# A three-product down projection in the experts' loop, with the x transposes one block ahead

### What is the reference?

```python
def expert_block(args):
    tok, w, e = args
    xb = h_pad[tok]
    y = (jax.nn.silu(xb @ w_gate[e]) * (xb @ w_up[e])) @ w_down[e]
    return y * w[:, None].astype(y.dtype)
```

### What was edited?

The down weights of an expert are split too, in two pieces, by ScalarE (high) and VectorE (low, over the raw weights); the transposed input of the down projection is split in the same way. `down` then makes three float32r products where it made one in float32. `turn_x` stands after `turn_h` and takes block b+3 instead of b+2, and the gathers, the copies and the index copies of the rows stand one block further ahead. Buffers move with it. Of four pieces of the gate and up split, ScalarE makes one ahead of the output copy (two before), VectorE one (none before). The diff, cut to its core:

```diff
+        hs_b = [bias_t[:, 3072:3072 + F], gate_row[:, 0:F]]
+        hsT_hi = parts("hsT_hi", 36992, 2 * F)
+        hsT_lo = nc.alloc_sbuf_tensor_at("hsT_lo", [P, 2 * F], F32R, offset=gate_at + 4 * F)[:, :]
+        dn_lo = parts("dn_lo", NGU * GU, NDN * DN)
+        dn_hi = parts("dn_hi", 32768, 2 * DN)
...
 
         def turn_h(pe, b, par):
             pe.wait_ge(s["hs_ready"], b + 2)
-            pe.wait_ge(s["hsT_ev"], b + 1)
+            pe.wait_ge(s["hsT_lo_ready"], b + 1)
             for k in range(KF):
-                mm = pe.transpose(ps[7][:, P * k:P * k + P], hs2[par][:, P * k:P * k + P], ident)
+                mm = pe.transpose(ps[7][:, P * k:P * k + P], hs_b[par][:, P * k:P * k + P], ident)
             mm.then_inc(s["hsT_done"], 1)
 
         def down(pe, b, par, e):
-            pe.wait_ge(s["dn_here"], e + 1)
-            pe.wait_ge(s["hsT_ev"], b + 2)
+            pe.wait_ge(s["dn_lo_ready"], DN_PIECES * e + DN_PIECES)
+            pe.wait_ge(s["hsT_lo_ready"], b + 2)
             pe.wait_ge(s["y_evA"], b + 1)
             pe.wait_ge(s["y_evD"], b + 1)
             for n in range(2):
                 for k in range(KF):
-                    mm = pe.matmul(ps[4 + n][:, :], hsT2[par][:, P * k:P * k + P], dn_cols(e, k, n), start=(k == 0), stop=(k == KF - 1))
+                    cols = slice(F * par + P * k, F * par + P * k + P)
+                    hi, lo = dn_cols(dn_hi, 2, e, k, n), dn_cols(dn_lo, NDN, e, k, n)
+                    for i, (hp, wp) in enumerate(((hsT_hi, hi), (hsT_hi, lo), (hsT_lo, hi))):
+                        mm = pe.matmul(ps[4 + n][:, :], hp[:, cols], wp, start=(k == 0 and i == 0), stop=(k == KF - 1 and i == 2))
             mm.then_inc(s["y_done"], 1)
 
         def gu_cols(w, e, k):
             return w[:, bass.ds((e % 2) * GU + k * F, KD * F + F)].rearrange("p (a f) -> p a f", f=F)[:, ::KD, :]
 
-        def dn_cols(e, k, n):
-            return raw_dn[:, bass.ds((e % NDN) * DN + (k * D + 512 * n), 512)]
+        def dn_cols(w, ring, e, k, n):
+            return w[:, bass.ds((e % ring) * DN + (k * D + 512 * n), 512)]
 
         def first_block(eng, b, e, e_before, split, pieces):
...
                 dve.tensor_tensor(w_lo[:, bass.ds((e % 2) * GU + j * PIECE, PIECE)], raw_gu[:, bass.ds((e % NGU) * GU + j * PIECE, PIECE)],
                                   w_hi[:, bass.ds((e % 2) * GU + j * PIECE, PIECE)], ALU.subtract).then_inc(s["w_lo_ready"], 1)
 
+        def dn_split_hi(act, b, e, pieces):
+
+            act.wait_ge(s["dn_here"], e + 1)
+            for j in pieces:
+                act.activation(dn_hi[:, bass.ds((e % 2) * DN + j * DN_PIECE, DN_PIECE)], raw_dn[:, bass.ds((e % NDN) * DN + j * DN_PIECE, DN_PIECE)],
+                               ACT.Copy).then_inc(s["dn_hi_ready"], 1)
+
+        def dn_split_lo(dve, b, e, pieces):
+            for j in pieces:
+                dve.wait_ge(s["dn_hi_ready"], DN_PIECES * e + (1 + j))
+                dve.tensor_tensor(dn_lo[:, bass.ds((e % NDN) * DN + j * DN_PIECE, DN_PIECE)], raw_dn[:, bass.ds((e % NDN) * DN + j * DN_PIECE, DN_PIECE)],
+                                  dn_hi[:, bass.ds((e % 2) * DN + j * DN_PIECE, DN_PIECE)], ALU.subtract).then_inc(s["dn_lo_ready"], 1)
+
         def rms_act(act, count, t, src):
 
             act.activation(hr[t % 2], src, ACT.Square, accum_out=st[:, t:t + 1]).then_inc(s["ssq_ready"], 1)
...
 
         def copy_hT(act, b, par):
             act.wait_ge(s["hsT_done"], b + 2)
-            act.activation(hsT2[par], ps[7][:, 0:F], ACT.Copy).then_inc(s["hsT_ev"], 1)
+            if not (isinstance(b, int) and b < 2):
+                act.wait_ge(s["y_done"], b - 1)
+            act.activation(hsT_hi[:, F * par:F * par + F], ps[7][:, 0:F], ACT.Copy).then_inc(s["hsT_hi_ready"], 1)
 
         def store_acc(act, j):
...
                 dve.tensor_tensor(x_lo[:, D * par + 512 * j:D * par + 512 * j + 512], ps[j][:, :],
                                   x_hi[:, D * par + 512 * j:D * par + 512 * j + 512], ALU.subtract).then_inc(s["xT_lo"], 1)
 
+        def copy_hT_lo(dve, b, par):
+
+            dve.wait_ge(s["hsT_hi_ready"], b + 1)
+            dve.tensor_tensor(hsT_lo[:, F * par:F * par + F], ps[7][:, 0:F], hsT_hi[:, F * par:F * par + F], ALU.subtract).then_inc(s["hsT_lo_ready"], 1)
+
         def weigh(dve, b, u, e):
 
             par = u % 2
             dve.wait_ge(s["silu_ready"], b + 1)
             if not (isinstance(b, int) and b == 0):
                 dve.wait_ge(s["hsT_done"], b)
-            dve.scalar_tensor_tensor(out=hs2[par].rearrange("p (k q) -> p q k", k=KF), in0=silu2[par].rearrange("p (q k) -> p q k", k=KF),
+            dve.scalar_tensor_tensor(out=hs_b[par].rearrange("p (k q) -> p q k", k=KF), in0=silu2[par].rearrange("p (q k) -> p q k", k=KF),
                                      scalar=rows_in[u][:, bass.ds(D + e, 1)], in1=ps[2 + par][:, F:2 * F].rearrange("p (q k) -> p q k", k=KF),
                                      op0=ALU.mult, op1=ALU.mult).then_inc(s["hs_ready"], 1)
...
             pool.wait_ge(s["tab_ready"], 3)
             nblk = pool.value_load(end_i[0:1, EXP - 1:EXP], min_val=0, max_val=MAXBLK)
 
+            gather(pool, 4, 0, last_token)
+
             def body(b, u):
                 named, returns = idx_s[:, u % 2:u % 2 + 1], pool.to_reg(b + 1)
 
-                gather(pool, b + 4, u, last_token)
+                gather(pool, b + 5, (u + 1) % 4, last_token)
 
                 copied, before = pool.to_reg(b + 2), pool.to_reg(16 * b)
                 pool.wait_ge(s["acc_first"], 16 * NT // 2)
...
             turn_x(pe, 1, 1)
             gate_up(pe, 0, 0, 0)
             turn_h(pe, 0, 0)
+            turn_x(pe, 2, 2)
             gate_up(pe, 1, 1, expert_of(pe, 1))
 
             def body(b, u):
-                turn_x(pe, b + 2, (u + 2) % 4)
                 down(pe, b, u % 2, expert_of(pe, b))
                 turn_h(pe, b + 1, (u + 1) % 2)
+                turn_x(pe, b + 3, (u + 3) % 4)
                 gate_up(pe, b + 2, u % 2, expert_of(pe, b + 2))
 
             all_blocks(pe, nblk, body)
...
             store_acc(act, NT - 1)
             act.wait_ge(s["tab_ready"], 3)
             nblk = act.value_load(end_i[0:1, EXP - 1:EXP], min_val=0, max_val=MAXBLK)
-            act.sem_inc(s["hsT_ev"], 1)
             act.sem_inc(s["y_evA"], 1)
             copy_xT_act(act, 0, 0)
             act.wait_ge(s["acc_out"], 16 * NT // 2)
...
             first_block(act, 1, e1, 0, split_hi, range(PIECES))
             copy_xT_act(act, 1, 1)
             silu_act(act, 0, 0)
+            act.wait_ge(s["tok_w_out"], 16)
+            first_block(act, 0, 0, None, dn_split_hi, range(DN_PIECES))
             copy_hT(act, 0, 0)
+            first_block(act, 1, e1, 0, dn_split_hi, range(DN_PIECES))
+            copy_xT_act(act, 2, 0)
             first_block(act, 2, expert_of(act, 2), e1, split_hi, range(PIECES))
 
             def body(b, u):
                 silu_act(act, b + 1, (u + 1) % 2)
-                e, e_before = expert_of(act, b + 3), expert_of(act, b + 2)
-                copy_xT_act(act, b + 2, u % 2)
-                first_block(act, b + 3, e, e_before, split_hi, (0, 1))
+                e, e_before, e_last = expert_of(act, b + 3), expert_of(act, b + 2), expert_of(act, b + 1)
+                first_block(act, b + 3, e, e_before, split_hi, (0,))
                 act.wait_ge(s["y_done"], b + 1)
                 if not (isinstance(b, int) and b < 2):
                     act.wait_ge(s["y_out"], 16 * b - 16)
                 act.activation(y_sb[u % 2][:, 0:512], ps[4][:, :], ACT.Copy).then_inc(s["y_evA"], 1)
                 copy_hT(act, b + 1, (u + 1) % 2)
-                first_block(act, b + 3, e, e_before, split_hi, (2, 3))
+                copy_xT_act(act, b + 3, (u + 1) % 2)
+                first_block(act, b + 3, e, e_before, split_hi, (1, 2, 3))
+                first_block(act, b + 2, e_before, e_last, dn_split_hi, range(DN_PIECES))
 
             all_blocks(act, nblk, body)
...
 
             nblk = dve.value_load(end_i[0:1, EXP - 1:EXP], min_val=0, max_val=MAXBLK)
             dve.sem_inc(s["hs_ready"], 1)
+            dve.sem_inc(s["hsT_lo_ready"], 1)
             dve.sem_inc(s["y_evD"], 1)
             copy_xT_dve(dve, 0, 0)
             e1 = expert_of(dve, 1)
             first_block(dve, 1, e1, 0, split_lo, range(PIECES))
             copy_xT_dve(dve, 1, 1)
             weigh(dve, 0, 0, 0)
+            first_block(dve, 0, 0, None, dn_split_lo, range(DN_PIECES))
+            copy_hT_lo(dve, 0, 0)
+            first_block(dve, 1, e1, 0, dn_split_lo, range(DN_PIECES))
+            next_rows(dve, 4, 0)
+            copy_xT_dve(dve, 2, 0)
             first_block(dve, 2, expert_of(dve, 2), e1, split_lo, range(PIECES))
 
             def body(b, u):
-                weigh(dve, b + 1, (u + 1) % 4, expert_of(dve, b + 1))
-                next_rows(dve, b + 4, u)
-                copy_xT_dve(dve, b + 2, u % 2)
```

(21 more changed lines are left out.)

### Where does the old version spend its time?

One profiled execution on the slowest core, in us unless ns is written; L12 is line 12 of the kernel. 1 busy time (PEld: TensorE's weight loads), 2 busy tenths in 40 slices (PEclk: granted clock), 3 DMA queues, 4 the chain that ended last, 5 costly groups with the idle time before them and its releaser, 6 DMA issues.

```text
span 1853.2 us, 28900 instructions
## 1 busy us (share of the span) xinstructions
PE 1788.0 (96%) x7675; PEld 1260.8 (68%) x7676; DVE 1035.9 (56%) x1847; ACT 710.1 (38%) x1240; POOL 271.8 (15%) x210
## 2 busy tenths in 40 slices
PE   6999998999999999899899999999999999999998
PEld 5788865687888645445567667677676676776675
DVE  5389668676322125555455667645465565576553
ACT  5212347514311112100344556444444454465442
POOL 0000000000000000000122232233322222222232
PEclk9999989999999999999999999999999999999999
DMA  4211111011141211510487889977777888789973
GB/s 156 91 46 46 40 29 41 7 52 35 51 153 51 105 73 57 204 40 23 173 279 264 288 280 370 357 251 249 237 270 269 272 286 290 253 299 357 350 255 48
DMA packets 99223, 324.21 MB, mean 175 GB/s; under 512 B 15392, under 2 KB 48288, under 8 KB 74208
## 3 DMA queue, kind: packets, MB, share of 16 engines
q1 hardware_dynamic: 68816, 241.89, 34.3%
q0 software_dynamic: 28048, 73.20, 16.7%
q10 hardware_dynamic: 2304, 8.39, 1.1%
HBM read 299.02 MB, written 56.89 MB: 192 GB/s over the span
## 4 chain that ended last, share of the span: by engine, by line
PE 87%; DMA 6%; DVE 3%; ACT 2%; issue 1%; SPq 0%; ACTq 0%; DVEq 0%
PE ps L404 24%; PE ps L421 15%; PE ps L930 14%; PE ps L959 6%; DMA main<-w_up 5%; PE ps L843 5%; PE ps L874 5%; PE ps L391 4%; PE ps L948 3%; PE ps L856 2%; PE ps L383 2%; PE ps L1015 1%; PE ps L411 1%; PE ps L361 1%; ACT probs L529 1%
## 5 line engine op out<-in xcount | busy, mean ns | idle before, releaser
L421 PE MATMUL ps<-main,rest 128*128 x736 | 331.2, 593 | 0.0
L449 DVE TENSOR_TENSOR w_lo<-main,w_hi (+1 forms) x256 | 296.7, 1219 | 26.2 <-ACT w_hi L443 26.1
L404 PE MATMUL ps<-w_hi,x_hi 128*128 (+1 forms) x752 | 301.5, 401 | 4.5 <-DVE x_lo L675 3.5
L404 PE MATMUL ps<-w_hi,x_lo 128*128 (+1 forms) x752 | 294.4, 392 | 0.0
L404 PE MATMUL ps<-w_lo,x_hi 128*128 (+1 forms) x752 | 293.7, 391 | 0.0
L443 ACT ACTIVATE w_hi<-main (+1 forms) x256 | 257.0, 1061 | 37.4 <-SPq L294 36.5
L421 PEld LDWEIGHTS ps<-main,rest 128*128 128x128 f32 x736 | 132.7, 190 | 132.2 <-issue 132.2
L684 DVE SCALAR_TENSOR_TENSOR rest<-rest,ps 128x256 f32<-128x256 f32 x93 | 61.9, 666 | 193.4 <-ACT rest L568 192.7
L675 DVE TENSOR_TENSOR x_lo<-ps,x_hi 128x512 fp32r<-128x512 f32 x188 | 121.1, 686 | 82.0 <-ACT x_hi L544 82.0
L404 PEld LDWEIGHTS ps<-w_hi,x_hi 128*128 128x128 f32 x752 | 141.7, 188 | 33.1 <-issue 6.6
L404 PEld LDWEIGHTS ps<-w_hi,x_lo 128*128 128x128 f32 x752 | 141.3, 188 | 30.1
(11 more groups left out here) (238 smaller groups left out, 2510.9 us busy)
## 6 DMA issues: line engine op xcount, KB each, us to landing
main<-w_gate SPq DMA_DIRECT2D x64, 1024.0 KB, 6.9
main<-w_up SPq DMA_DIRECT2D x64, 1024.0 KB, 9.7
main<-w_down SPq DMA_DIRECT2D x64, 1024.0 KB, 11.7
g_raw<-w_in SPq DMA_DIRECT2D x16, 512.0 KB, 3.8
x_first<-x SPq DMA_DIRECT2D x8, 512.0 KB, 8.0
ag_raw<-w_in SPq DMA_DIRECT2D x8, 512.0 KB, 7.0
wo_sb<-w_o SPq DMA_DIRECT2D x1, 4096.0 KB, 15.4
main<-x SPq DMA_DIRECT2D x8, 512.0 KB, 3.3
```

The source lines that it names most:

```text
L404: mm = pe.matmul(ps[2 + par][:, :], xp[:, cols], gu_cols(wp, e, k), start=(k == 0 and i == 0), stop=(k == KD - 1 and i == 2))
L421: mm = pe.matmul(ps[4 + n][:, :], hsT2[par][:, P * k:P * k + P], dn_cols(e, k, n), start=(k == 0), stop=(k == KF - 1))
L449: dve.tensor_tensor(w_lo[:, bass.ds((e % 2) * GU + j * PIECE, PIECE)], raw_gu[:, bass.ds((e % NGU) * GU + j * PIECE, PIECE)], w_hi[:, bass ...
```

### How long did it take before?

| what | value |
|---|---|
| median of three runs | 1858.48 us (1858.1 to 1860.84) |
| the profiled execution | 1855.08 us, its span 1853.2 us |
| PE (TensorE matmul) busy | 1788.0 us, 96% |
| DVE (VectorE) busy | 1035.9 us, 56% |
| ACT (ScalarE) busy | 710.1 us, 38% |
| POOL (GpSimd) busy | 271.8 us, 15% |
| chain that ended last | PE 87%, DMA 6%, DVE 3%, ACT 2% |
| mean granted TensorE clock | 0.992 of full |

### What was expected?

The prediction took TensorE, never idle in the experts' loop, as the bound: 1858.5 - 63 + 20 (VectorE late) + 4 (first splits) + 8 (DMA) = 1827 us, put at 1832 for later weight loads; range 1808 to 1857 us.

### Did it help?

About level: a run takes 0.28% less time than it did.

| kernel | median us | beside it, before | ratio (95% interval) |
|---|---|---|---|
| with the change | 1852.91 (10 runs, 1849.76 to 1854.74) | 1858.29 (10 runs) | 0.9972 (0.9961 to 0.9983) |

The account below looks back on a forecast made before the run.

Parts of the forecast that it names:

- the forecast gave back 37: Loop losses set against the 63 us gain: 20, 4 and 8 us, then 1827 raised to 1832 for later weight loads.
- What bounds the loop, and what the change takes away: Experts' loop: TensorE never idle; down projection 2.75 us instead of 3.43, about 0.68 us off each of 92 blocks, 63 us.
- Where VectorE becomes the limit: At least 36 blocks with both splits: VectorE needs 9.9 us against TensorE's 9.3; some 0.6 us each, 20 us in all.
- The DMA share as the brake: Where nine of ten blocks bring new weights: DMA share already 0.97, block not far below 9.8 us, 8 us taken back.
- The splits ahead of the first blocks: Before the loop's first blocks: the added splits of the down weights cost 4 us.
- The strongest way to a slower kernel: Stretches of new experts: late weight-buffer releases make loads the chain, 40 blocks at 10.6 us, with the start 1866 us.

### Why was the prediction wrong?

The forecast was 1832 us, 1808 to 1857; measured were 1852.9. The direction was right and the range held the result, but the size was off: 26 us were forecast, 5.4 came. That the range held it is luck: no term of it stood for the chain of scatters to the output. At TensorE's own new rate the 92 blocks of the loop would take 854 us, and they took 925: 71 us were lost where the forecast gave back 37.

**What bounds the loop, and what the change takes away: right.** The forecast had TensorE as what held the kernel before, and the trace has it busy for 865.9 us of 870 in the middle of the loop. The down projection was put at 2.75 us instead of 3.43, and the trace has 2.72. The Trainium skill, "FP8 and Floating Point Precision", TensorE Precision Notes, says that a true float32 product goes four times through the array; three products in the reduced format, taken as one time through each, are an estimated three quarters of that, and the trace has 2.72 / 3.43 = 0.79.

**Where VectorE becomes the limit: right in kind, low in size.** The forecast gave 9.9 us of VectorE's work to a block that splits both the gate and up weights and the down weights, and at least 36 such blocks; the trace has 9.75 us busy and exactly 36. It charged 0.6 us of delay for each, 20 us in all. Measured was an interval of 11.10 us against TensorE's 9.28. Part of it is VectorE's idle time, 1.35 us for each such block, which the forecast had left out: a first piece of the low rest was placed right behind the weighting, and it waits for a piece that ScalarE makes 1.7 us after SiLU, because ScalarE's queue reads three expert numbers in between, at 0.54 us each. With half of each scatter left out the 36 blocks still take 10.74 us, and cutting VectorE's split of the down weights to an eighth then gave 24 us, so that much is VectorE's. With both cut the 36 blocks still take 10.0 us; what holds them there is not shown.

**The scatters to the output: left out, and the main cause.** No term of the forecast had them. Each block's result is added to the output by an indirect DMA that must wait for the one before. The loop took 10.0 us a block before and should take 9.3 now. Between 1000 and 1800 us a scatter took 8.4 us in the mean before and takes 9.2 with the change, and about 1 us passes from its landing to the start of the next: 10.2 us a block. Before, 53 of 91 scatters started within 1.2 us of the landing of the one before; with the change 81 do, and the scatters are 40.6% of the chain that ended last between 930 and 1800 us, where they were 0.9%. The experiment that shows it: with half the rows in each scatter the changed kernel takes 1828.1 us and the kernel before 1848.2, so the change is worth 20.0 us, near the 26 forecast, and with the whole scatter it is worth 5.4. With bytes put back by a copy that no engine waits for until the end, it still took 1835.2 us, so it is the length of the chain more than the load. Cutting VectorE's work alone, by 2 us in each of 64 blocks, left the kernel at 1849.5.

**The DMA share as the brake: the wrong form of it.** The forecast read the share of 0.97 as a lack of bandwidth in the stretches of new experts and charged 8 us. The share never rose: it is 0.91 from 1100 to 1200 us after, at some 10.4 us a block where the forecast had 9.8 as the floor, and 0.86 over the loop in both kernels. What was short was one dependent chain of transfers, and it could be seen before: in the stretch from 1000 to 1800 us GpSimd waited 215 us, in 38 of 78 cases, for the landing of the scatter before.

**The splits ahead of the first blocks: too dear.** 4 us were forecast; the first weighting of the loop comes at 911.1 instead of 910.1 us.

**The strongest way to a slower kernel: the wrong transfers.** The forecast had the weight loads become the chain in every stretch of new experts, with 1866 us. They were 1.3% of the chain between 930 and 1800 us, less than the 10.8% before; it was the transfers on the output side that became one. The 1866 us don't follow from their own terms either: 40 blocks 0.6 us longer, 52 blocks 0.7 us shorter and 4 us at the start make some 1851 us, which is no slower kernel.

What stays open: why a scatter takes longer after the change, by 0.8 us in the mean and 1 to 2 us in the median. One that took 12.1 us ran beside three weight loads, and a gather now mostly starts 0.3 us behind a scatter's issue, where before it often stood several us away; no run here separates the two. Nor does one separate the two things that wait for a landing, the next scatter and the copy that refills its output buffer: a third output buffer was not tried.

### What carries over to other kernels?

Before an engine's share of a loop is cut, list every chain that runs once an iteration with a wait on itself, DMAs with issue to landing included, and compare each, with the time from landing to the next start, with the new period and not the old: here 8.4 and 1.0 us fitted under 10.0 and not under 9.3. When two limits lie close together, relieving one alone can show next to nothing (3 us for VectorE, 24 once the scatters were short), so an experiment on one of them proves little until the other is out of the way. And a high DMA share is not the test: here the chain of dependent transfers was nearly full (81 of 91 scatters started within 1.2 us of the landing before) at a DMA share of 0.86.

### What did the runs show that I had not expected?

- Loading an expert number from a table in SBUF into a register holds an engine's queue for 0.54 us on ScalarE and about 0.7 us on VectorE. Three in a row are 1.6 and 2.1 us of a 9.3 us block. The Trainium skill, "Advanced Engine Details and Errata", Clock Domains, gives VectorE's sequencer 0.96 GHz and ScalarE's 1.2; by that ratio, 0.54 us on ScalarE make an estimated 0.68 us on VectorE, and the traces agree with about 0.7.
- Moving these loads ahead of the wait that hid them cost 9 us with half scatters (1837.5 us against 1828.1), though it cut VectorE's wait for ScalarE from 95.2 to 36.3 us.
- Scatters of equal size took 3.0 to 12.8 us from issue to landing in one execution of the changed kernel.
